# Building a convolution's diagonal weights on VectorE, and gating the first loads of a hybrid decoder trunk

## The chip, the cores and the metric

The kernel runs on 8 cores of one Trainium2 chip, two dies of four cores each. Every core runs the same program on its own part of the batch, and no core waits for another. A core has five engines with a queue of instructions each: TensorE (PE in the profile; its weight loads are PEld), VectorE (DVE), ScalarE (ACT), GpSimd (POOL) and SyncE (SP). Each queue runs in order; an instruction that waits for a semaphore holds everything behind it on its engine. Engines read and write SBUF, TensorE writes to PSUM, and DMA engines move data between HBM and SBUF. In this program SyncE issues the plain DMAs, and GpSimd those that turn float32 weights into bfloat16 on the way.

The metric is the device time in microseconds (us) of the slowest core, the median of several runs.

## The reference

One step of a four-layer decoder trunk with a prompt of 8 x 2048 tokens and a sample group of 128 x 4 tokens, 1024 features wide. Every layer is half a SwiGLU feed-forward (width 2816), a token mixer, and the other half feed-forward, each with an RMSNorm before and after:

```python
def trunk(x, ...):
    h = x
    for i in range(DEPTH):
        g = norm_g[i]
        f = swiglu(rmsnorm(h, g[0]), ffn_w_in[i, 0], ffn_w_down[i, 0])
        h = h + FFN_HALF * rmsnorm(f, g[1])
        xm = rmsnorm(h, g[2])
        # mixer: i = 0 conformer_conv, 1 short_gated_conv, 2 chunk_gmlp, 3 multiscale_pool
        h = h + rmsnorm(m, g[3])
        f = swiglu(rmsnorm(h, g[4]), ffn_w_in[i, 1], ffn_w_down[i, 1])
        h = h + FFN_HALF * rmsnorm(f, g[5])
    return h, st_a, st_b, st_c, st_d

def conformer_conv(x, buf, w_in, conv_w, conv_b, ln_g, ln_b, w_out):
    a = x @ w_in                                          # (B, L, 2D)
    glu = a[..., :D_MODEL] * jax.nn.sigmoid(a[..., D_MODEL:])
    ext = jnp.concatenate([buf.astype(glu.dtype), glu], axis=1)
    c = depthwise_conv(ext, conv_w) + conv_b              # 31 taps per feature
    c = jax.nn.silu(layernorm(c, ln_g, ln_b))
    return c @ w_out, ext[:, -(CONV_A_WIDTH - 1):]
```

The states of the mixers are outputs too.

## The kernel before

A core takes one prompt sequence and 64 sample tokens (16 sequences of 4). It works in two groups of 1024 prompt tokens; the sample tokens belong to the first. Within a group a token tile is 128 tokens (the sample tile, tile 8, has 64), and tiles 0 to 2, 3 to 5 and 6 to 8 form three wide tiles of 384, 384 and 320 columns (256 in the second group) for the matmuls whose output has features on the partitions. The residual stream `h` stays in SBUF. Weights come as 608 slots of 128 x 2048 values through a ring of 16 slots (`w_pump`, line 755): GpSimd issues each load when a slot is free and the planner's cap `WS.cap` allows it.

The order of work is not written by hand. Python generators (`chain_first`, `ev`, `conv`, `setup`, ...) ask a planner (`Sched`) for TensorE time; the planner keeps a modelled clock for every engine and DMA queue (`Prog.op`, `Prog.dma`; `mb` is a transfer's size in the model), and appends each instruction to its engine's list when the model says that it would come. What the lists hold then runs on the chip in that order, with semaphores for all dependencies. So a change of the model's costs or due times moves instructions in the lists everywhere behind it.

*The start.* `load_x` (line 896) loads a token tile by a SyncE DMA. `chain_first` does this for each tile of the first group and then `pre`: ScalarE squares and sums (L85), VectorE adds epsilon (L87), GpSimd raises to the power -0.5 (`rstd`, L86 on POOL, 0.55 us), VectorE scales the tile by that and by the gain vector `gpre` (L88), TensorE transposes it (L84) and ScalarE or VectorE copies the transposes into `xn`. In the kernel before, the nine token loads and the first sixteen weight loads are all issued at once, in the first 10 us.

*Constants.* `setup` (line 1848) loads and builds what the mixers need: it starts at 60 us of the planner's clock. Among its steps is the load of `wmx` (the chunk mixer's matrices), which VectorE casts to bfloat16 (L89, 128x1024).

*Entry to the convolution.* `mixer_a` (line 1021) runs the GLU matmuls (L83, 16 of 384 columns for each of 8 feature blocks and wide tile), with the eviction by ScalarE (tanh) and VectorE (L88, out of PSUM). The 31 taps are applied as matmuls with diagonal weights of 32 x 32; four tiles of them, 128 x 2048 each, are products of a stack of unit matrices (`sstack`) and the taps (`wex`). `mkw` (line 1058) builds them, in each group, with `tensor_tensor` (L86) on GpSimd. At the same time the last token tile of the feed-forward before still has to go through `post` and `pre` (L86, L87, L88 on VectorE, pow on GpSimd), and TensorE's list has its transposes in the middle of the GLU matmuls. Copies of shifted rows (L89, 32x1136) and DMAs prepare the input of the convolution.

Nearly every instruction is recorded in a helper (`_CALL`, lines 82 to 92; DMAs at line 242), so the profile's line numbers name the kind of operation: L83 matmul, L84 transpose, L85 activation, L86 tensor_tensor, L87 tensor_scalar, L88 scalar_tensor_tensor, L89 copy, L90 memset, L91 affine_select.

Of the kernel before, what the change touches and what calls it, by code (L numbers as in the profile page):

```python
# [25 lines left out]
SLOT_EL = 2048  # L26
# [76 lines left out]
class Prog:  # L103
# [124 lines left out]
    def dma(self, q, pairs, key, reads=(), writes=(), mb=None, transpose=False):  # L228
        deps = self._deps(reads, writes)
        self._emit_waits(q, deps)  # L230
        sk = ('d', key)
        if sk not in self.semh:
            self.semh[sk] = self.stack.enter_context(self.nc.semaphore("ds_%d" % len(self.semh)))
            self.dcount[sk] = 0
        sem = self.semh[sk]
        start = self._start(q, deps)
        for out, in_ in pairs:
            self.dcount[sk] += 16
            if transpose:
                self.streams[q].append(lambda e, out=out, in_=in_, sem=sem: e.dma_start(out=out, in_=in_, transpose=True).then_inc(sem, 16))  # L240
            else:
                self.streams[q].append(lambda e, out=out, in_=in_, sem=sem: e.dma_start(out=out, in_=in_).then_inc(sem, 16))  # L242
            start += 0.55 if q == 'pool' else 0.65
        self.efree[q] = start
        if mb is None:
            mb = 0.3
        if q == 'pool':
            d = max(start + 1.2, self.dfree[q]) + mb / 0.2
        else:
            shared = self.dfree['pool'] > start + 1.0  # L250
            d = max(start + 1.2, self.dfree[q]) + mb / (0.1 if shared else 0.2)
            if shared:
                self.dfree['pool'] += mb / 0.2
        self.dfree[q] = d
        tok = (sk, self.dcount[sk])
        self.tend[tok] = d + 0.8
        self._record(tok, reads, writes)
        return tok
# [332 lines left out]
def build_program():  # L591
# [37 lines left out]
    with contextlib.ExitStack() as st:  # L629
# [106 lines left out]
        class WS:  # L736
            nxt = 0
            free = list(range(RING))
            slot = {}
            cap = 2  # L740

# [12 lines left out]

        def w_pump():
            while WS.nxt < min(len(plan), WS.cap) and WS.free:
# [6 lines left out]
                if kind == 'cast':  # L763
                    p.dma('pool', [(A.at(slot_off(k), [SLOT_EL], BF16), wst[arg])], ('w', s), writes=[('ws', s)], mb=1.0)
                elif kind == 'raw':
# [129 lines left out]

        def load_x(g_, t):
            src = xs[:, :] if t.idx == 8 else xp[g_ * GP + t.idx * 128:g_ * GP + (t.idx + 1) * 128, :]
            return p.dma('sp', [(h[0:t.P, t.idx, :], src)], ('x', t.idx), writes=[('h', t.idx)], mb=0.5)

        def chain_first(g_, t, after, hook):  # L900
            if after is not None:
                yield Flag(after)
            tok = load_x(g_, t)
            S.set(('xl', t.idx))
            if hook is not None:
                hook()
            yield p.t(tok)
            yield from pre(t, gpre, 'gpre', 0, 'pe')

# [120 lines left out]
        def mixer_a(k, g_, nts, taus, nextlane):  # L1030
# [6 lines left out]
            def init():  # L1037
# [12 lines left out]
                p.dma('pool', [(exts[:, :, 0:30, :].rearrange("p c r s -> p c (r s)"), saT[:, :, :])], 'saT', writes=['exts_st'], mb=2.0)  # L1050
                yield p.rt_r(['exts_st'])
                for c in range(8):
# [7 lines left out]
            def mkw():  # L1060
                for i in range(4):
                    yield Flag(('slot', (g_, 'W', i)))
                    off = lent_open((g_, 'W', i), [('W', i)])
                    wv.append(A.at(off, [64, 32], BF16))
                    tok = p.op('pool', I.tensor_tensor(out=wv[i], in0=sstack.unsqueeze(1).broadcast_to([128, 64, 32]),
                                                      in1=wex[:, i * 64:(i + 1) * 64].unsqueeze(2).broadcast_to([128, 64, 32]), op=ALU.mult),
# [787 lines left out]
        def setup():  # L1854
# [10 lines left out]
            k = yield from grab(P_TMP)  # L1865
            tok = p.dma('sp', [(tmp[k], wmx[:, :, :].rearrange("p a b -> p (a b)"))], 'wmx', writes=[('tmp', k)])
            yield p.t(tok)
            tok = p.op('dve', I.tensor_copy(out=wmT.rearrange("p a b -> p (a b)"), in_=tmp[k]), reads=[('tmp', k)], writes=['wmT'])
            P_TMP.give(k)
            yield p.t(tok) + 2.0  # L1870
            tok = aff(wmT, ALU.is_ge, 0.0, 0, [[0, 8], [1, 128]], -1, ['wmT'])
            tok2 = p.dma('sp', [(TC.rearrange("p a b -> p (a b)"), cbs[0:1, :].partition_broadcast(128))], 'cbs', writes=['TC'])
            yield max(p.t(tok), p.t(tok2))

# [18 lines left out]
            tok = p.dma('sp', [(M[0:64, 512:1024], ws4[:, :, :].rearrange("p a b -> p (a b)"))], 'ws4', writes=[mid])  # L1893
            yield p.t(tok)
            p.op('dve', I.memset(M[0:64, 0:64], 0.0), writes=[mid])
# [104 lines left out]

        def cap(n):
            def f():
                WS.cap = max(WS.cap, n)
                w_pump()
            return f

        taus = groups[0][0]
        load_gain(gpre, 'gpre', 0)
        hooks = {0: cap(2), 2: cap(4), 4: cap(6), 6: cap(9), 8: cap(10 ** 9)}
        for t in taus:  # L2010
            S.spawn(chain_first(0, t, ('xl', t.idx - 1) if t.idx else None, hooks.get(t.idx)))
        S.spawn(setup(), 60.0)
        start(0)
# [91 lines left out]
```

## Time and profile before

| what | value |
|---|---|
| three runs | 4714.99, 4820.31, 4714.24 us; median 4714.99 |
| profiled execution | 4714.75 us, span 4713.2 us on core 7 |
| spans of the eight cores | 4700.4 to 4713.2 us |
| TensorE busy | 4614.4 us, 98% of the span |
| VectorE, ScalarE, GpSimd busy | 38%, 27%, 14% |
| granted TensorE clock, mean | 0.994 of full speed |
| chain of work that ended last | 93% TensorE, 2% VectorE, 1% each issue, DMA, SyncE, ScalarE |

One of the three runs is 2% longer than the others; it fell into a slower state of the chip that any kernel shows at times, and such runs are left out of comparisons. The profile is of the slowest core. All times in the rows below count from the first instruction of that core. A row's idle time stands in square brackets with what ended it; only TensorE's idle time is lost time here, since TensorE is the engine that is nearly always busy.

### The profile page before, as it was taken

Reading aid. Unit: us, or ns where it says so; the run is one execution under the profiler, and the core shown is the slowest. Engines: PE = TensorE matmul, PEld = TensorE weight load, DVE = VectorE, ACT = ScalarE, POOL = GpSimd, SP = SyncE. Lnnn points to the kernel's source line nnn. Section 1 sums busy time; section 2 is a strip of 40 time slices with the busy share of each in tenths; the row PEclk is TensorE's granted clock in tenths of the full one; section 3 lists DMA queues with packets and bytes.
Section 4 is the critical chain, followed back from the end, with each engine's and each line's share of the span. In section 5 each row is a group of like instructions: output and inputs, shape, how many; then the busy total and the mean of one; then the engine's idle time right before and its main releaser. Section 6 shows DMA issues by size and latency. Waiting matters only on the chain.

```text
span 4713.2 us, 83008 instructions; the slowest of 8 cores (4700.4 to 4713.2 us)
## 1 busy us (share of the span) xinstructions
PE 4614.4 (98%) x30510; PEld 2719.1 (58%) x30510; DVE 1767.7 (38%) x3074; ACT 1290.4 (27%) x2496; POOL 644.5 (14%) x1110
## 2 busy tenths in 40 slices
PE   7998999999999999999999989999999999999999
PEld 4555656556555555565646466565665655656564
DVE  3257232364232452326232374222633226232522
ACT  2125222233121431215121243122332225121421
POOL 2121110011010120102010211010110102010210
PEclk9999999999999999999999999999999999999999
DMA  8335636264353453534556246263642626435371
GB/s 171 60 69 113 117 67 118 50 108 84 61 105 66 89 97 62 114 63 80 101 127 111 54 79 121 54 117 57 115 83 55 122 50 123 81 72 104 54 123 41
DMA packets 228859, 416.67 MB, mean 88 GB/s; under 512 B 115103, under 2 KB 137887, under 8 KB 228446
## 3 DMA queue, kind: packets, MB, share of 16 engines
q0 software_dynamic: 88592, 319.79, 39.1%
q1 hardware_dynamic: 139870, 91.56, 8.2%
q8 instruction: 252, 4.13, 0.4%
q14 instruction: 145, 1.19, 0.1%
HBM read 682.92 MB, written 12.71 MB: 148 GB/s over the span
## 4 chain that ended last, share of the span: by engine, by line
PE 93%; DVE 2%; issue 1%; DMA 1%; SPq 1%; ACT 1%; POOL 0%; DVEq 0%; ACTq 0%; POOLq 0%
PE ps L83 92%; DVE big L88 1%; PE ps L84 1%; SPq L242 1%; ACT big L85 1%; DVE big L86 1%; DMA big<-xp 1%; DMA big<-wmx 1%; DVE big L89 1%; DVE big L87 0%; DMA big<-big 0%; POOL big L86 0%; DVEq L167 0%; POOL big L90 0%; POOL big L242 0%
## 5 line engine op out<-in xcount | busy, mean ns | idle before, releaser
L83 PE MATMUL ps<-big 128*128 128x384 bf16 (+6 forms) x29758 | 4581.3, 322 | 49.1 <-DVE big L86 15.0
L83 PEld LDWEIGHTS ps<-big 128*128 128x128 bf16 (+1 forms) x29758 | 2675.6, 99 | 1922.3 <-issue 139.2
L85 ACT ACTIVATE big<-ps 128x384 f32<-128x384 f32 (+4 forms) x1525 | 879.9, 580 | 2913.9 <-PE ps L83 2780.3
L86 DVE TENSOR_TENSOR big<-ps,big 128x384 bf16<-128x384 f32 (+7 forms) x1374 | 856.1, 623 | 1869.2 <-PE ps L83 1852.2
L88 DVE SCALAR_TENSOR_TENSOR big<-big 128x1024 bf16<-128x1024 f32 (+8 forms) x555 | 595.6, 1078 | 192.5 <-POOL big L86 128.5
L242 POOL DMA_DIRECT2D big<-wst x608 | 326.7, 540 | 2493.4 <-PE ps L83 2313.4
L86 POOL TENSOR_TENSOR big<-big 128x1 f32<-128x1 f32 (+1 forms) x442 | 298.2, 676 | 1518.6 <-DVE big L87 1346.8
L85 ACT ACTIVATE big<-big 128x1024 bf16<-128x1024 f32 (+5 forms) x452 | 348.2, 786 | 452.2 <-DVE big L88 312.3
L87 DVE TENSOR_SCALAR big<-big 128x1 f32<-128x1 f32 (+4 forms) x463 | 84.8, 184 | 749.3 <-ACT big L85 736.3
L84 PE MATMUL ps<-big 128*128 128x128 bf16 (+1 forms) x752 | 56.4, 219 | 40.0 <-DVE big L88 31.9
L89 DVE COPY big<-big 32x1136 bf16<-32x1136 bf16 (+2 forms) x229 | 82.8, 361 | 13.0 <-PE ps L83 4.3
L84 PEld LDWEIGHTS ps<-big 128*128 128x128 bf16 (+1 forms) x752 | 46.3, 99 | 61.6 <-issue 53.5
L86 DVE TENSOR_TENSOR big<-big 128x384 bf16<-128x384 f32 (+12 forms) x112 | 61.2, 555 | 9.0 <-ACT big L85 3.0
L85 ACT ACTIVATION_READ_ACCUMULATOR big<-ps 128x1 f32 (+1 forms) x221 | 42.9, 194 | 0.0
L86 DVE TENSOR_TENSOR big<-big,ps 128x1024 f32<-128x1024 f32 (+1 forms) x36 | 40.6, 1129 | 3.5 <-PE ps L83 1.5
L88 DVE SCALAR_TENSOR_TENSOR big<-big,ps 128x384 bf16<-128x384 f32 (+1 forms) x64 | 28.5, 445 | 35.0 <-PE ps L83 32.0
L85 ACT ACTIVATION_READ_ACCUMULATOR big<-big 128x1 f32 (+1 forms) x221 | 41.5, 188 | 0.0
L85 ACT ACTIVATE big<-ps,big 128x256 bf16<-128x256 f32 (+1 forms) x72 | 32.1, 452 | 33.8 <-PE ps L83 32.6
L87 DVE TENSOR_SCALAR big<-ps,big 128x256 f32<-128x256 f32 (+1 forms) x72 | 31.8, 458 | 22.7 <-ACT big L85 22.0
L88 DVE SCALAR_TENSOR_TENSOR big<-ps,big 128x384 f32<-128x384 f32 (+2 forms) x64 | 31.2, 507 | 23.0 <-PE ps L83 19.2
L91 POOL TENSOR_SCALAR_AFFINE_SELECT big<-big 128x64 bf16<-128x64 bf16 (+7 forms) x50 | 12.5, 257 | 48.4 <-DVE big L90 22.5
L85 ACT ACT_TABLE_LOAD x5 | 6.4, 1283 | 14.4 <-DMA big<-xp 10.3
(9 smaller groups left out, 21.1 us busy)
## 6 DMA issues: line engine op xcount, KB each, us to landing
big<-wst POOLq DMA_DIRECT2D x608, 512.0 KB, 7.7
big<-gains SPq DMA_DIRECT2D x52, 512.0 KB, 11.2
big<-xp SPq DMA_DIRECT2D x16, 512.0 KB, 9.7
yp<-big SPq DMA_DIRECT2D x16, 512.0 KB, 4.0
big<-big SPq DMA_DIRECT2D x64, 71.0 KB, 2.5
big<-big SPq DMA_DIRECT2D x64, 70.8 KB, 2.6
big<-big SPq DMA_DIRECT2D x48, 64.0 KB, 2.4
big<-dwx SPq DMA_DIRECT2D x4, 512.0 KB, 4.4
```

Source lines behind the costliest of these rows:

```text
L83: 'matmul': lambda e, *a, **k: e.matmul(*a, **k),
L84: 'transpose': lambda e, *a, **k: e.transpose(*a, **k),
L85: 'activation': lambda e, *a, **k: e.activation(*a, **k),
L86: 'tensor_tensor': lambda e, *a, **k: e.tensor_tensor(*a, **k),
L87: 'tensor_scalar': lambda e, *a, **k: e.tensor_scalar(*a, **k),
L88: 'scalar_tensor_tensor': lambda e, *a, **k: e.scalar_tensor_tensor(*a, **k),
L89: 'tensor_copy': lambda e, *a, **k: e.tensor_copy(*a, **k),
L91: 'affine_select': lambda e, *a, **k: e.affine_select(*a, **k),
L242: self.streams[q].append(lambda e, out=out, in_=in_, sem=sem: e.dma_start(out=out, in_=in_).then_inc(sem, 16))
```

## The change

The product of `mkw` moves from GpSimd to VectorE. At the start, weight loads are no longer issued at once: the cap begins at 0; when tiles 1, 4 and 7 have been loaded the cap rises to 2, 4 and 7 and the first of the new weight loads waits for that tile (`reads`); after tile 7 the cap is lifted. Token tiles 3 and 6 wait for weight slots 0 and 2 to land, and the gain vector is loaded after tile 0. The planner's model of the two DMA queues sharing bandwidth is changed, `setup` starts at 105 instead of 60 us of its clock, sizes are given for two constants, and 6 or 8 us of modelled slack are added behind four loads.

```diff
@@ -247,10 +247,10 @@
         if q == 'pool':
             d = max(start + 1.2, self.dfree[q]) + mb / 0.2
         else:
-            shared = self.dfree['pool'] > start + 1.0
-            d = max(start + 1.2, self.dfree[q]) + mb / (0.1 if shared else 0.2)
-            if shared:
-                self.dfree['pool'] += mb / 0.2
+            d = max(start + 1.2, self.dfree[q])
+            m1 = min(mb, max(0.0, 0.1 * (self.dfree['pool'] - d)))
+            d += m1 / 0.1 + (mb - m1) / 0.2
+            self.dfree['pool'] += m1 / 0.2
@@ -737,7 +737,7 @@
-            cap = 2
+            cap = 0
@@ -752,7 +752,7 @@
-        def w_pump():
+        def w_pump(reads=()):
...
-                    p.dma('pool', [(A.at(slot_off(k), [SLOT_EL], BF16), wst[arg])], ('w', s), writes=[('ws', s)], mb=1.0)
+                    p.dma('pool', [(A.at(slot_off(k), [SLOT_EL], BF16), wst[arg])], ('w', s), reads=reads, writes=[('ws', s)], mb=1.0)
@@ -893,18 +893,31 @@
-        def load_x(g_, t):
+        def load_x(g_, t, reads=()):
             src = xs[:, :] if t.idx == 8 else xp[g_ * GP + t.idx * 128:g_ * GP + (t.idx + 1) * 128, :]
-            return p.dma('sp', [(h[0:t.P, t.idx, :], src)], ('x', t.idx), writes=[('h', t.idx)], mb=0.5)
-
-        def chain_first(g_, t, after, hook):
-            if after is not None:
-                yield Flag(after)
-            tok = load_x(g_, t)
+            return p.dma('sp', [(h[0:t.P, t.idx, :], src)], ('x', t.idx), reads=reads, writes=[('h', t.idx)], mb=0.5)
+
+        FIRST = {1: (0, 2), 4: (2, 4), 7: (4, 7)}
+
+        def chain_first(g_, t):
+            reads = ()
+            if t.idx in (3, 6):
+                key = ('slot', (g_, 'fi', 0, 0, t.idx // 3 - 1, 0))
+                yield Flag(key)
+                reads = [slot_of(key[1])]
+            elif t.idx:
+                yield Flag(('xl', t.idx - 1))
+            tok = load_x(g_, t, reads)
+            if t.idx == 0:
+                load_gain(gpre, 'gpre', 0)
             S.set(('xl', t.idx))
-            if hook is not None:
-                hook()
             yield p.t(tok)
+            if t.idx in FIRST:
+                WS.cap = FIRST[t.idx][1]
+                w_pump([('h', t.idx)])
+                if t.idx == 7:
+                    WS.cap = 10 ** 9
+                    w_pump()
             yield from pre(t, gpre, 'gpre', 0, 'pe')
@@ -1048,7 +1061,7 @@
-                yield p.rt_r(['exts_st'])
+                yield p.rt_r(['exts_st']) + 8.0
@@ -1062,7 +1075,7 @@
-                    tok = p.op('pool', I.tensor_tensor(out=wv[i], in0=sstack.unsqueeze(1).broadcast_to([128, 64, 32]),
+                    tok = p.op('dve', I.tensor_tensor(out=wv[i], in0=sstack.unsqueeze(1).broadcast_to([128, 64, 32]),
@@ -1863,14 +1876,14 @@
-            tok = p.dma('sp', [(tmp[k], wmx[:, :, :].rearrange("p a b -> p (a b)"))], 'wmx', writes=[('tmp', k)])
-            yield p.t(tok)
+            tok = p.dma('sp', [(tmp[k], wmx[:, :, :].rearrange("p a b -> p (a b)"))], 'wmx', writes=[('tmp', k)], mb=0.5)
+            yield p.t(tok) + 6.0
...
@@ -1998,18 +2011,10 @@
-        load_gain(gpre, 'gpre', 0)
-        hooks = {0: cap(2), 2: cap(4), 4: cap(6), 6: cap(9), 8: cap(10 ** 9)}
         for t in taus:
-            S.spawn(chain_first(0, t, ('xl', t.idx - 1) if t.idx else None, hooks.get(t.idx)))
-        S.spawn(setup(), 60.0)
+            S.spawn(chain_first(0, t))
+        S.spawn(setup(), 105.0)
```

Three pieces of the engines' lists show what this moves. GpSimd at the start; `big` is all of SBUF, `wst` the weight stream, 128x1 the pow of a tile's norm, and a name in brackets is the semaphore waited for (ds_7 and ds_12 are the loads of tiles 1 and 4). Before:

```order
L242 DMA big<-wst 128x2048 x16
L86 TENSOR_TENSOR big<-big 128x1 [waits es_dve] x8
L86 TENSOR_TENSOR big<-big 64x1 [waits es_dve]
L242 DMA big<-wst 128x2048 [waits ds_7,es_pe]
L242 DMA big<-wst 128x2048 [waits ds_8,es_pe]
```

Now:

```order
L86 TENSOR_TENSOR big<-big 128x1 [waits es_dve]
L242 DMA big<-wst 128x2048 [waits ds_7]
L242 DMA big<-wst 128x2048
L86 TENSOR_TENSOR big<-big 128x1 [waits es_dve] x3
L242 DMA big<-wst 128x2048 [waits ds_12]
L242 DMA big<-wst 128x2048
L86 TENSOR_TENSOR big<-big 128x1 [waits es_dve] x3
L242 DMA big<-wst 128x2048 [waits ds_17]
L242 DMA big<-wst 128x2048 x11
```

The sixteen weight loads went from ahead of all nine pow operations to two, two and twelve between them, each lot behind a token tile.

SyncE's list at the same time; ds_9 and ds_14 are the landings of weight slots 0 and 2, `xp` the prompt's tokens. Now:

```order
L242 DMA big<-xp 128x1024
L242 DMA big<-gains 128x1024
L242 DMA big<-xp 128x1024 x2
L242 DMA big<-xp 128x1024 [waits ds_9]
L242 DMA big<-xp 128x1024 x2
L242 DMA big<-xp 128x1024 [waits ds_14]
L242 DMA big<-xp 128x1024
L242 DMA big<-xs 64x1024
```

Before, the gain load came first and the nine token loads followed without a wait.

VectorE at the entry to the convolution in the first group; 64x1024 belongs to the sample tile, 128x384 out of `ps` (PSUM) to the GLU, 32x1136 to the shifted rows. Before:

```order
L90 MEMSET big 128x8x30
L90 MEMSET big 128x8x2
L87 TENSOR_SCALAR big<-big 64x1
L86 TENSOR_TENSOR big<-ps,big 64x1024
L88 SCALAR_TENSOR_TENSOR big<-big,ps 128x384
L88 SCALAR_TENSOR_TENSOR big<-big 64x1024
L88 SCALAR_TENSOR_TENSOR big<-big,ps 128x384
L87 TENSOR_SCALAR big<-big 64x1
L88 SCALAR_TENSOR_TENSOR big<-big,ps 128x384
L88 SCALAR_TENSOR_TENSOR big<-big 64x1024
L88 SCALAR_TENSOR_TENSOR big<-big,ps 128x384
L89 COPY big<-big 32x1136 x6
```

Now:

```order
L86 TENSOR_TENSOR big<-ps,big 64x1024
L86 TENSOR_TENSOR big<-big 128x2048
L88 SCALAR_TENSOR_TENSOR big<-big,ps 128x384
L88 SCALAR_TENSOR_TENSOR big<-big 64x1024
L88 SCALAR_TENSOR_TENSOR big<-big,ps 128x384
L86 TENSOR_TENSOR big<-big 128x2048
L88 SCALAR_TENSOR_TENSOR big<-big,ps 128x384
L87 TENSOR_SCALAR big<-big 64x1
L88 SCALAR_TENSOR_TENSOR big<-big,ps 128x384
L89 COPY big<-big 32x1136 x2
L88 SCALAR_TENSOR_TENSOR big<-big 64x1024
L86 TENSOR_TENSOR big<-big 128x2048
```

One product (128x2048) stands just ahead of the first row shown and its memsets; the second, third and fourth stand among the sample tile's steps and the evictions. On TensorE the GLU matmuls ahead of that tile's transposes went from 72 to 88. Elsewhere in the convolution some evictions, copies and scalings change places; before and behind the mixer the lists are nearly the same.

## Rows read from the trace of the kernel before

**Rows 1.** The page, part 1: busy us (share of the span) xinstructions.

```profile
PE 4614.4 (98%) x30510; PEld 2719.1 (58%) x30510; DVE 1767.7 (38%) x3074; ACT 1290.4 (27%) x2496; POOL 644.5 (14%) x1110
```

**Rows 2.** TensorE's waits: who <- releaser: us in total, times, longest us.

```profile
PE ps L84 <- DVE big L88: 31.9, 6, 15.3
...
PE ps L83 <- DVE big L88: 11.5, 6, 5.4
```

**Rows 3.** Timeline of the start: start us, us, engine, instruction, xcount [idle before <-releaser].

```profile
10.34 1.28 ACT L85 ACT_TABLE_LOAD   x1 [10.34 <-DMA big<-xp]
...
15.29 1.01 PE L84 MATMUL ps<-big 128*128 128x128 bf16 x8 [15.29 <-DVE big L88]
...
27.31 5.46 PE L83 MATMUL ps<-big 128*128 128x384 bf16 x24 [1.26 <-ACT big L85]
...
33.05 5.36 PE L83 MATMUL ps<-big 128*128 128x384 bf16 x32
...
56.92 0.40 PE L84 MATMUL ps<-big 64*128 64x64 bf16 x8
```

**Rows 4.** Landing: tokens 0:60 us, weights 0:12, weights 100:700, tokens 2380:2450.

```profile
DMA to landing us min/median/max: 8.8/21.8/34.3
...
DMA to landing us min/median/max: 13.8/47.0/73.2
...
DMA to landing us min/median/max: 5.0/7.5/17.6
...
DMA to landing us min/median/max: 3.4/4.1/4.3
```

**Rows 5.** Timeline, 58 to 85 us, around the constant wmx.

```profile
58.45 0.70 SPq L242 DMA_DIRECT2D big<-wmx  x1
...
83.40 0.69 DVE L89 CAST big<-big 128x1024 bf16<-128x1024 f32 x1 [9.24 <-DMA big<-wmx]
...
84.70 55.37 PE L83 MATMUL ps<-big 128*128 128x320 bf16 x354 [7.52 <-DVE big L86]
```

**Rows 6.** Windows: stretch, us, busy per engine (x), clock, DMA share, GB/s.

```profile
84.70:88.20 3.50, 3.50 (x13) 1.91 (x14) 0.57 (x2) 0.00 (x0) 1.17 (x2) 0.50 1.09 219
315.10:320.30 5.20, 5.15 (x23) 2.69 (x24) 4.49 (x10) 0.60 (x1) 0.00 (x0) 0.50 0.80 200
2699.10:2702.80 3.70, 3.69 (x13) 1.82 (x14) 1.99 (x3) 1.15 (x2) 3.70 (x3) 0.54 1.07 223
2718.90:2723.30 4.40, 4.38 (x17) 2.27 (x18) 0.56 (x1) 0.00 (x0) 0.00 (x0) 0.61 0.00 0
...
420.00:440.00 20.00, 19.38 (x214) 10.24 (x212) 19.45 (x32) 17.41 (x36) 5.62 (x11) 1.00 0.67 134
```

**Rows 7.** Timeline, first group, entry to the convolution.

```profile
293.42 8.89 PEld L83 LDWEIGHTS ps<-big 128*128 128x128 bf16 x56 [0.41 <-issue]
...
294.87 1.21 DVE L86 TENSOR_TENSOR big<-ps,big 64x1024 f32<-64x1024 f32 x1
...
302.57 11.35 POOL L86 TENSOR_TENSOR big<-big 128x2048 bf16<-128x2048 f32 x4
302.92 0.55 DVE L88 SCALAR_TENSOR_TENSOR big<-big,ps 128x384 bf16<-128x384 f32 x1 [0.30 <-ACT big L85]
...
306.84 8.16 DVE L88 SCALAR_TENSOR_TENSOR big<-big 64x1024 bf16<-64x1024 f32 x1 [3.37 <-POOL big L86]
...
315.15 0.58 PE L84 MATMUL ps<-big 64*128 64x64 bf16 x8 [8.77 <-DVE big L88]
```

**Rows 8.** Timeline, second group, the same place.

```profile
2692.93 5.94 DVE L89 COPY big<-big 128x240 bf16<-128x240 bf16 x1 [2.30 <-PE ps L83]
...
2699.11 9.64 PE L83 MATMUL ps<-big 128*128 128x384 bf16 x48 [2.38 <-DVE big L88]
...
2710.99 0.61 PE L84 MATMUL ps<-big 128*128 128x128 bf16 x8 [2.24 <-DVE big L88]
...
2718.92 6.29 PE L83 MATMUL ps<-big 128*128 128x384 bf16 x29 [2.12 <-DVE big L88]
```

More of the change, by code:

```diff
@@ L1871, in setup @@
             tok = aff(wmT, ALU.is_ge, 0.0, 0, [[0, 8], [1, 128]], -1, ['wmT'])
-            tok2 = p.dma('sp', [(TC.rearrange("p a b -> p (a b)"), cbs[0:1, :].partition_broadcast(128))], 'cbs', writes=['TC'])
-            yield max(p.t(tok), p.t(tok2))
+            tok2 = p.dma('sp', [(TC.rearrange("p a b -> p (a b)"), cbs[0:1, :].partition_broadcast(128))], 'cbs', writes=['TC'], mb=0.5)
+            yield max(p.t(tok), p.t(tok2)) + 6.0
             def fn(b):
@@ L1893, in setup @@
             tok = p.dma('sp', [(M[0:64, 512:1024], ws4[:, :, :].rearrange("p a b -> p (a b)"))], 'ws4', writes=[mid])
-            yield p.t(tok)
+            yield p.t(tok) + 6.0
             p.op('dve', I.memset(M[0:64, 0:64], 0.0), writes=[mid])
@@ L1999, in start @@
             S.spawn(lane())
[L2001 to L2005, printed above, removed]
         taus = groups[0][0]
-        load_gain(gpre, 'gpre', 0)
-        hooks = {0: cap(2), 2: cap(4), 4: cap(6), 6: cap(9), 8: cap(10 ** 9)}
         for t in taus:
-            S.spawn(chain_first(0, t, ('xl', t.idx - 1) if t.idx else None, hooks.get(t.idx)))
-        S.spawn(setup(), 60.0)
+            S.spawn(chain_first(0, t))
+        S.spawn(setup(), 105.0)
         start(0)
```

## The prediction, made before the change was run

> **What bounds the kernel now.** I read the page first: TensorE is busy 98% of the span [rows 1], so only its idle time and its slow stretches can be won, and the other engines matter only where they hold it up. The table of who waited for whom gives TensorE's idle time by releaser [rows 2]: 31.9 us before transposes that VectorE's L88 released and 11.5 us before matmuls, 5.4 us of it in one piece. The timeline then shows where these lie. Three places hold nearly everything that the change touches:
>
> - The start. The first feed-forward matmul begins at 27.31 us, and the transposes of the last token tile at 56.92 us [rows 3].
> - One wait at 77 to 84.70 us: VectorE stands 9.24 us at the cast of the constant `wmx`, whose load was issued at 58.45 us and needed 24.86 us; behind the cast the PSUM evictions queue up, and TensorE stands still for 7.52 us [rows 5].
> - The entry to the convolution, once per token group. In the first group GpSimd builds the diagonal weights in about 3.6 us each (11.35 us for three of them and a small operation between), and in that time a VectorE operation on 64x1024 takes 8.16 us, where one of that size took 1.21 us just before; TensorE then waits 8.77 us for the transposes of the last tile [rows 7]. In the second group a copy of 240 columns takes 5.94 us, and TensorE waits 2.38, 2.24 and 2.12 us [rows 8].
>
> After such a wait the granted clock is at its lower level, 1.2 GHz: 0.50 from 84.7 to 88.2 us and from 315.1 to 320.3 us, 0.54 and 0.61 in two stretches of the second group [rows 6]. The time lost is the length times what is missing to 1: 1.75, 2.6, 1.7 and 1.7 us.
>
> **The sum.** It is made against the profiled execution, 4714.75 us (span 4713.2), which is 0.2 us from the median of the three runs, 4714.99. The shown core is the slowest.
>
> *The constants.* In the new program the setup is queued later by the planner: 22 evictions of 384 and 11 of 320 columns stand ahead of the cast on VectorE, against 11 and 5. An eviction of 384 columns belongs to 16 matmuls, half of the row of 32 that took 5.36 us [rows 3], 2.7 us; one of 320 columns, 2.25 us. 22 x 2.7 + 11 x 2.25 = 84 us after the first matmul, so the cast is reached at about 105 us. Nothing holds the load itself back: on SyncE's queue it stands behind the same gain load as before, so it should land near 83 us, as now. The wait goes with 20 us to spare, and its slow clock with it: 7.5 + 1.75 = **9.3 us won**. The 6 us of planner's slack in front of the later setup steps only move small operations on VectorE and GpSimd; cost 0, hidden under matmuls that no longer wait for them.
>
> *The convolution's entry.* Removed: four products per group on GpSimd. Added: the same four on VectorE. No VectorE row of this shape exists; 1024 float32 columns take 1.21 us [rows 7], so 2048 take about 2.4 us, 9.7 us per group. That row is the nearest, the same operation on the same engine; the bounds of one are its 1.21 us and GpSimd's 3.6 us. What of it is on the path? From the order, with durations of before: in the first group product 1 runs while VectorE waits for the last down matmul. Products 2 and 3 stand between the last tile's steps. I put those in line: scale 295.0 to 296.1, product 2 to 298.5, eviction 299.1, residual 300.4, eviction 301.0, product 3 to 303.4, eviction and small steps to 305, the copies to 306, the normalised tile to 307.2, transposes ready at about 307.3. TensorE reaches them after 88 matmuls of 0.168 us, 14.7 us from 293.4 [rows 7], at 308.1, because the new order puts 88, not 72, ahead of them. The margin is under 1 us, so I charge 2 us per group for what I have not seen. In the first group 8.77 + 2.6 - 2 = **9.4 us won**; in the second, where the three waits sum to 6.74 and the clock to 3.4, 10.1 - 2 = **8.1 us won**. What VectorE gains against its 9.7 us: 6.9 us of the stretched operation in the first group, and 3.37 us that it stood idle for GpSimd [rows 7].
>
> That VectorE is held up by GpSimd is in the rows: the operation with two SBUF operands was stretched, while one with an operand in PSUM took its usual 0.55 us at 302.92, inside the same GpSimd stretch [rows 7]. The Trainium skill, "SBUF — State Buffer", section "Who interferes with whom", says that a VectorE instruction with two SBUF inputs and a GpSimd instruction that reads SBUF exclude each other for the whole length of whichever came first. The trace agrees; but the rule speaks against this change too, and what it would do here is the third rival.
>
> *The start.* The sum of the work up to the last tile's transposes is the same, 144 matmuls of 384 columns and nine sets of transposes; only when they can run changes. Token tiles no longer share the DMA engines with sixteen weight loads. Then they took 8.8 us to 34.3 us to land; alone they take 4.1 us [rows 4], and each further 512 KB about 2.4 us at 219 GB/s [rows 6]. So tile 0 lands at about 5.2 us, the gain at 7.6, tiles 1 and 2 at 10.0 and 12.4. From landing to VectorE's scaling of the tile and the transposes the first tile needs 6 us; after that ScalarE and VectorE, not the loads, set the pace, and the first matmul comes at about 20.5 us, 6.8 us earlier than now. Then the added waits bite. GpSimd's queue waits for tile 1, tile 4 and tile 7 before weights 0, 2 and 4; SyncE's waits for weight 0 and weight 2 before tiles 3 and 6. Behind GpSimd's waits stand the pow operations of the tiles' norms, behind SyncE's the other tiles, and later the constants. A weight load on a calm queue takes 7.5 us [rows 4]. Weight 0: 10.0 + 7.5 = 17.5 us, in time. Tile 3, with weight 1 in the way: 17.6 + 4.1 + 2.4 = 24.1; tiles 4 and 5 at 26.5 and 28.9. Weight 2: 34.1 us, about when the transposes of tile 5 end. Tile 6: 40.7, tile 7: 43.1, weight 4: 50.7 us, needed at about 50.4. TensorE stands some 4 us around the transposes of tiles 3 to 5, then runs 112 matmuls and three sets of transposes, 20.4 us, to about 54.5 against 56.92 now: **2.5 us won**. Bounds: 6.8 us, if no gate binds, and a loss, second rival.
>
> Sum: 4714.75 - 9.3 - 9.4 - 8.1 - 2.5 = **4685 us**, 0.6% less than before. With other work in the convolution merely reordered, I put its later waits at their old sum.
>
> **Rivals.**
>
> 1. *VectorE becomes the bound in the convolution.* For: it is busy 19.45 of 20 us at 420 to 440 us [rows 6], so products at the entry could come out again at its end, and the margin above is thin. Against: the stretched operations give back about as much as the products cost. If all 9.7 us per group end on the path, the two entries give 11.4 - 9.7 = 1.7 and 10.1 - 9.7 = 0.4 us, and the time is 4714.75 - 9.3 - 2.5 - 2.1 = **4701 us**.
> 2. *The gates at the start starve TensorE* (slower than before). The chain is tile 1, weight 0, tile 3 to 5, weight 2, tile 6 and 7, weight 4. If each hand-off costs what loads cost under load, 13.8 us for a weight and 21.8 us for the tiles behind it [rows 4], then weight 0 lands at 23.8, tile 4 at 45.6, weight 2 at 59.4, tile 7 at 81.2 and weight 4 at 95 us, 44.6 us after it is needed. On top of the forecast that is 4714.75 - 29.3 + 44.6 = **4730 us**. It decides in favour of slower as soon as weight 4 lands 29.3 us after its use, at 80 us. Against: the loads of this chain are few and mostly alone on the engines, which is the case of 4.1 and 7.5 us.
> 3. *The products hold up GpSimd's pow.* The mechanism of rows 7 turned round: a pow that stands behind a product waits up to 2.4 us, twice per group, and the clock falls once, 1.7 us; 6.5 us per group in place of my 2 us. That gives 4685 + 9 = **4694 us**. The rule cited above from the Trainium skill is the one by which this would happen. In my line only the first pow of each group meets a product, and there an eviction stands behind it anyway.
> 4. *The convolution's end gets shorter too.* VectorE's L88 held TensorE up to 5.4 us in one piece there [rows 2]; if the new order spreads that and its like in the second group, 10 us more: **4675 us**.
> 5. *The wait on `wmx` stays*, because its load slips as well: 4685 + 9.3 = **4694 us**. Against: 20 us of margin.
>
> **How the numbers follow.** The forecast has a chance of 0.58, rival 1 0.17, rival 2 0.04, rival 3 0.08, rival 4 0.10, rival 5 0.03. The forecast by itself covers 4677 to 4693: 4 us each way for the start, which is met gate by gate within 1 us, and 2 us for each entry. The range takes in rivals 1, 3, 4 and 5, 4672 to 4702; it leaves out rival 2 and the tails, under 0.2. A measurement of this kernel tells about 2%, 94 us, from no change; all cases lie inside, so within 2% gets 0.97, faster 0.02, slower 0.01.
>
> **What would show it.** The start: first matmul near 20.5 us, last transposes near 54.5 us, weight 4 landing near 51 us. The constants: no VectorE wait on `wmx`, no lower clock near 80 us. The entry: no VectorE operation over 3 us, the products at 2.4 us, no TensorE wait over 2 us before the last tile's transposes. I am wrong if a TensorE wait of over 5 us stands at one of the three places, or if those after 390 us grow by as much as the entries shrink.

## The result, and the profile after

The changed kernel takes 4685.46 us (median of six runs), against 4718.9 us for six runs of the kernel before. Its profiled execution has a span of 4684.5 us on core 2, before 4713.2 on core 7. The ratio of the times is 0.9931, 95% interval 0.9916 to 0.9947: 0.7% less, which the interval tells from no change, but under the 2% that counts as faster here, and within 1 us of the forecast. Some executions are slower, with a lower granted clock on some cores; the ratios and lowest times below leave them out, and the medians over cores leave out the cores concerned (4 and 5 of g1, 0 and 1 of g2, 4 to 7 of i3).

The parts do not all agree with the forecast as well as the sum does. TensorE's busy time and its waits on core 2, against [rows 1, 2]:

```profile
PE 4599.8 (98%) x30333; PEld 2718.0 (58%) x30502; DVE 1764.9 (38%) x3076; ACT 1295.3 (28%) x2501; POOL 622.3 (13%) x1102
```

```profile
PE ps L84 <- DVE big L88: 14.9, 3, 11.6
...
PE ps L83 <- DVE big L86: 10.5, 8, 4.0
...
PE ps L83 <- DMA big<-big: 6.7, 2, 4.7
...
PE ps L83 <- DVE big L88: 0.6, 2, 0.4
```

The lines of L86 and of the DMA in the kernel before:

```profile
PE ps L83 <- DVE big L86: 15.0, 6, 7.5
...
PE ps L83 <- DMA big<-big: 3.6, 2, 2.6
```

The two lines of [rows 2], 31.9 and 11.5 us, are 14.9 and 0.6 us now (11.6 of the 14.9 is the time before the first transpose). The 7.5 us that hung on `wmx` [rows 5] have left the line of L86. A wait on a DMA in the convolution has grown.

**The entry, first group**, TensorE and then VectorE and GpSimd, against [rows 7]:

```profile
285.73 15.46 PE L83 MATMUL ps<-big 128*64 128x512 bf16 x92
301.12 0.40 PE L84 MATMUL ps<-big 64*128 64x64 bf16 x8
...
284.06 2.29 DVE L86 TENSOR_TENSOR big<-big 128x2048 bf16<-128x2048 f32 x1
...
297.40 0.56 DVE L88 SCALAR_TENSOR_TENSOR big<-big,ps 128x384 bf16<-128x384 f32 x1 [0.81 <-PE ps L83]
298.06 0.90 DVE L89 COPY big<-big 32x1136 bf16<-32x1136 bf16 x2
298.99 1.28 DVE L88 SCALAR_TENSOR_TENSOR big<-big 64x1024 bf16<-64x1024 f32 x1
300.19 2.28 DVE L86 TENSOR_TENSOR big<-big 128x2048 bf16<-128x2048 f32 x1
...
289.81 2.19 POOL L86 TENSOR_TENSOR big<-big 64x1 f32<-64x1 f32 x1
```

The operation that took 8.16 us takes 1.28. The last tile's transposes follow the matmuls without a wait; their operand was ready at 300.27 us, 0.85 us ahead. A product takes 2.28 us on VectorE. The last row is the third rival's mechanism: a pow of 0.55 us becomes 2.19 us beside a product; TensorE did not wait for it.

**The entry, second group**, against [rows 8]: the copy of 240 columns takes 0.22 us, not 5.94, and the waits of 2.38, 2.24 and 2.12 us are gone.

```profile
2674.72 0.22 DVE L89 COPY big<-big 128x240 bf16<-128x240 bf16 x1
...
2688.75 0.61 PE L84 MATMUL ps<-big 128*128 128x128 bf16 x8
```

**The low clocks** of [rows 6] are gone in the first group (first two rows, same columns), and in the second group the granted clock is 1.00 from 2670 to 2690 us, around the entry. The third row shows one that is left, around a wait of 4.03 us in the convolution; over the cores 13.7 us between 330 and 1000 us run at the lower clock, before 10.2:

```profile
84.70:88.20 3.50, 3.50 (x26) 2.37 (x25) 0.56 (x1) 0.93 (x2) 0.00 (x0) 1.00 1.02 142
301.10:306.30 5.20, 5.20 (x39) 3.24 (x39) 4.80 (x9) 1.47 (x3) 0.00 (x0) 1.00 1.17 194
...
378.30:385.20 6.90, 4.56 (x88) 3.88 (x92) 5.25 (x13) 3.02 (x6) 1.64 (x2) 0.51 0.84 152
```

**The start**, against [rows 3]:

```profile
10.20 1.28 DVE L88 SCALAR_TENSOR_TENSOR big<-big 128x1024 bf16<-128x1024 f32 x1 [2.23 <-DMA big<-gains]
...
21.96 2.72 PE L83 MATMUL ps<-big 128*128 128x384 bf16 x8 [1.26 <-ACT big L85]
...
25.41 6.38 PE L83 MATMUL ps<-big 128*128 128x384 bf16 x24 [0.73 <-ACT big L85]
...
29.50 1.11 POOL L242 DMA_DIRECT2D big<-wst  x2
...
30.59 0.49 ACT L85 ACTIVATE big<-ps 128x384 f32<-128x384 f32 x1 [4.16 <-PE ps L83]
30.98 1.05 ACT L85 ACTIVATE big<-big 128x1024 bf16<-128x1024 f32 x1
...
34.76 0.61 PE L84 MATMUL ps<-big 128*128 128x128 bf16 x8 [2.52 <-DVE big L87]
...
36.91 0.97 PE L84 MATMUL ps<-big 128*128 128x128 bf16 x8 [1.54 <-DVE big L88]
...
47.05 6.40 POOL L242 DMA_DIRECT2D big<-wst  x12
...
58.57 0.39 PE L84 MATMUL ps<-big 64*128 64x64 bf16 x8
```

The first feed-forward matmul comes 5.3 us earlier than in [rows 3], the last tile's transposes 1.7 us later. Over the eight cores their median is 56.9 us, before 56.5: nothing is won.

To compare all kernels, three stretches of the trace, each a median over the cores of the profiled run, in us. A: from the start to the sample tile's first down matmul of the first layer. B: from there to that tile's first layer norm matmul (one column) behind the convolution's taps, near 443 us; the expectation of h1 calls this point the next feed-forward, which comes later. C: from the start of its last down matmuls (the end of the first group, near 2445 us before) to TensorE's end; it holds the second group's convolution. The last column is the fastest run.

| kernel | A | B | C | TensorE's end | lowest time |
|---|---|---|---|---|---|
| before | 282.6 | 160.4 | 2253.0 | 4698.3 | 4714.2 |
| b0, base: before with plain copies | 281.8 | 161.1 | 2253.0 | 4699.2 | 4712.9 |
| g1, products | 282.0 | 165.7 | 2237.7 | 4688.0 | 4701.6 |
| g2, constants | 274.5 | 160.7 | 2253.4 | 4690.8 | 4706.6 |
| g4, memsets on GpSimd | 282.2 | 158.3 | 2252.8 | 4694.7 | 4711.7 |
| h1, products and queue model | 280.3 | 149.0 | 2239.9 | 4670.7 | 4687.9 |
| h2, gates and queue model | 285.3 | 161.8 | 2255.2 | 4702.3 | 4717.5 |
| i1, all but the gates | 272.3 | 150.1 | 2242.0 | 4667.3 | 4681.1 |
| after | 274.7 | 150.3 | 2242.4 | 4668.7 | 4683.0 |
| i2, after with plain copies | 275.5 | 150.3 | 2240.6 | 4668.8 | 4683.2 |
| h3, no SyncE gates | 268.8 | 149.8 | 2239.8 | 4660.6 | 4674.4 |
| i3, h3 and earlier weights | 270.3 | 150.2 | 2240.1 | 4662.3 | 4679.1 |
| h4, products twice | 276.0 | 161.2 | 2237.5 | 4675.5 | 4691.6 |

Of the change's gain, A gives 7.9 us, B 10.1 and C 10.6; of the 29.6 us at TensorE's end, 1.0 lies between B and C.

### The profile page after: what moved, and what is told of

It reads as the page before. It is cut to its first block, busy times and chain, and to the rows that moved or that the text cites. A ratio compares the mean times of both kernels' runs of the same rounds, so it can differ in the third digit from the quotient of the medians.

```text
span 4684.5 us, 82830 instructions; the slowest of 8 cores (4674.8 to 4684.5 us)
## 1 busy us (share of the span) xinstructions
PE 4599.8 (98%) x30333; PEld 2718.0 (58%) x30502; DVE 1764.9 (38%) x3076; ACT 1295.3 (28%) x2501; POOL 622.3 (13%) x1102
## 4 chain that ended last, share of the span: by engine, by line
PE 94%; DVE 2%; issue 1%; ACT 1%; DMA 1%; SPq 0%; POOL 0%; DVEq 0%; ACTq 0%; POOLq 0%
PE ps L83 93%; DVE big L88 1%; PE ps L84 1%; ACT big L85 1%; DVE big L86 1%; SPq L242 0%; DVE big L89 0%; DMA big<-xp 0%; DVE big L87 0%; DMA big<-gains 0%; DMA big<-big 0%; POOL big L86 0%; DVEq L167 0%; ACTq L167 0%; ACTq L269 0%
## 5 line engine op out<-in xcount | busy, mean ns | idle before, releaser
L83 PE MATMUL ps<-big 128*128 128x384 bf16 (+6 forms) x29589 | 4564.6, 321 | 49.5 <-ACT big L85 10.9
L86 DVE TENSOR_TENSOR big<-ps,big 128x384 bf16<-128x384 f32 (+7 forms) x1374 | 855.3, 623 | 1879.6 <-PE ps L83 1861.4
L88 DVE SCALAR_TENSOR_TENSOR big<-big 128x1024 f32<-128x1024 f32 (+8 forms) x555 | 585.9, 1060 | 184.5 <-POOL big L86 118.8
L86 POOL TENSOR_TENSOR big<-big 128x1 f32<-128x1 f32 (+2 forms) x434 | 274.5, 634 | 1511.5 <-DVE big L87 1346.5
L85 ACT ACTIVATE big<-big 128x1024 bf16<-128x1024 f32 (+6 forms) x453 | 349.2, 786 | 446.9 <-DVE big L88 306.5
L86 DVE TENSOR_TENSOR big<-big 128x384 bf16<-128x384 f32 (+13 forms) x120 | 79.5, 671 | 16.6 <-POOL big L91 9.3
L84 PE MATMUL ps<-big 128*128 128x128 bf16 (+1 forms) x744 | 56.0, 219 | 25.3 <-DVE big L88 14.9
L87 DVE TENSOR_SCALAR big<-ps,big 128x256 f32<-128x256 f32 (+1 forms) x72 | 32.4, 460 | 27.2 <-ACT big L85 26.6
L86 DVE TENSOR_TENSOR big<-big,ps 128x1024 f32<-128x1024 f32 (+1 forms) x36 | 40.7, 1130 | 3.1 <-PE ps L83 1.0
(9 smaller groups left out, 17.5 us busy)
```

Of the source, the lines that this page charges most:

```text
L83: 'matmul': lambda e, *a, **k: e.matmul(*a, **k),
L84: 'transpose': lambda e, *a, **k: e.transpose(*a, **k),
L85: 'activation': lambda e, *a, **k: e.activation(*a, **k),
L86: 'tensor_tensor': lambda e, *a, **k: e.tensor_tensor(*a, **k),
L87: 'tensor_scalar': lambda e, *a, **k: e.tensor_scalar(*a, **k),
L88: 'scalar_tensor_tensor': lambda e, *a, **k: e.scalar_tensor_tensor(*a, **k),
```

## The experiments

**Two bases.** b0 and i2 stand for the kernels before and after.

```diff
-  dma('sp', [(xn[:, :, t.sl], xmb[k][0:P, :])], ..., transpose=True)
+  dma('sp', [(xn[:, :, t.sl], xmb[k][0:P, :].rearrange("p (c t) -> p c t", c=8))], ...)
```

> The kernel before, except that the 93 DMAs that transpose a token tile within SBUF are plain copies of the same size (the transposition is left out, the lists of all engines stay in their order). It is the base for g1, g2 and g4, which have the same copies. Expected: 4710 to 4720 us, since no wait of the three places hangs on such a transfer: 8.8 us wait and a VectorE operation stretched to 8.2 us at the entry to the first convolution, 7.5 us wait near 77 us. Rival: the transposing DMAs load the DMA engines and hold back weights, then 10 us or more are won here.

> The changed kernel whole, with plain copies for the transposing DMAs: the base for h3, h4, i1 and i3. Theory: the copies change nothing, 4682 to 4687 us, last tile's transposes at 55 to 59 us, first down matmul of the sample tile at 273 to 277 us. Rival: the copies give 3 us or more, and h3's 4675 us is partly theirs.

Ratios to before 0.9987 (0.9937 to 1.0037) and 0.9926 (0.9911 to 0.9942). Both bases stand within 1 us of their originals in every stretch but one, i2's C, 1.8 us less.

**g1, the products alone.**

```diff
-  tok = p.op('pool', I.tensor_tensor(out=wv[i], in0=sstack..., in1=wex...))
+  tok = p.op('dve', I.tensor_tensor(out=wv[i], in0=sstack..., in1=wex...))
```

> b0 with one edit: VectorE builds the four diagonal weight tiles of each group, the rest of the change undone. Theory (the stretched operations at the entry were VectorE and GpSimd in each other's way): the 8.8 us wait before the last tile's transposes falls below 1.5 us, no VectorE operation at either entry takes over 3 us, and the two entries win about 9 and 11 us: about 20 us less than b0. The 7.5 us wait for wmx near 77 us stays. Rival (the products only change places, and 10 us more of VectorE come out at the convolution's end): within 3 us of b0.

Lowest time 4701.6 us, 11 under b0; ratio 0.9974 (0.9944 to 1.0004). C gives 15.3 us, but B is 4.6 us longer. In the first group the transposes came without a wait, and from the first down matmul to the first tap matmul of the convolution 13.6 us were won; behind it more was lost, for TensorE's idle time from there to the end of B went from 9.1 to 22.5 us. TensorE and SyncE's queue on core 0:

```profile
382.91 4.57 PE L83 MATMUL ps<-big 128*32 128x256 bf16 x42 [1.30 <-issue]
396.93 5.22 PE L83 MATMUL ps<-big 128*32 128x256 bf16 x128 [9.45 <-DMA big<-big]
...
315.83 64.39 SPq L242 DMA_DIRECT2D big<-big  x48
381.66 0.35 SPq L242 DMA_DIRECT2D o_sa_n<-big  x1
384.13 56.00 SPq L242 DMA_DIRECT2D big<-big  x49
```

The eight DMAs of shifted rows of the last feature block start at 384.13 us, the first of them lands at 396.39, and TensorE waits 9.45 us for them. So theory and rival each held for one group. What ended SyncE's waits in front of those DMAs, 380 to 386 us:

```profile
SPq L167 <- PE ps L83: 1.9, 1, 1.9
SPq L167 <- ACT big L85: 1.4, 1, 1.4
```

The second is the store of the sample state (`o_sa_n`), issued at 381.66; the first, which came later (384.08), is TensorE's release of their buffer.

**g2, the constants alone.**

```diff
-  S.spawn(setup(), 60.0)
+  S.spawn(setup(), 105.0)        # with 6.0 of slack behind wmx, cbs and ws4, mb=0.5
```

> b0 with the constants' part alone: setup starts at 105 of the planner's clock, sizes for the two constants, 6 us of slack. Theory: the 7.5 us wait of TensorE at 77 to 85 us and the 1.8 us of half clock behind it go, 6 to 9 us less than b0; the convolution keeps its 8.8 us wait. Rival (a later setup makes another constant late): a new wait of over 4 us at 85 to 250 us, time within 3 us of b0.

A gives 7.3 us, B and C nothing; no TensorE wait over 1 us between the start and the entry. Lowest time 4706.6 us; the ratio, 0.9985 (0.9958 to 1.0012), can't tell 6 us.

**g4, GpSimd busy without reading SBUF.**

```diff
-  tok = p.op('pool', I.tensor_tensor(out=wv[i], in0=sstack..., in1=wex...))
+  for _ in range(2):
+      tok = p.op('pool', I.memset(wv[i], 0.0), ..., cost=0.93)
```

> b0 with each product on GpSimd replaced by two memsets of the same 128x2048 tile, so that GpSimd works at the same places for about as long, but reads nothing from SBUF; the diagonal weights are left out (zeros); the lists of the other four engines are those of b0. If it is GpSimd's reading of SBUF that holds up VectorE's two-operand operation: the 8.16 us operation takes about 1.3 us, the wait before the last tile's transposes falls from 8.8 to 2 to 4 us, the 240-column copy of the second group falls from 5.9 to under 1 us, and 9 to 16 us are won against b0. Rival (any work on GpSimd, or the order alone, makes the stretch): the operation stays within 1 us of 8.2 us and the time within 3 us of b0.

Core 7, VectorE, GpSimd and TensorE at the first entry, then the copy of the second:

```profile
304.02 1.28 DVE L88 SCALAR_TENSOR_TENSOR big<-big 64x1024 bf16<-64x1024 f32 x1 [3.46 <-POOL big L86]
...
305.87 7.59 DVE L89 COPY big<-big 32x1136 bf16<-32x1136 bf16 x6
...
303.87 7.82 POOL L90 MEMSET big<- 128x2048 bf16 x4
...
305.45 0.39 PE L84 MATMUL ps<-big 64*128 64x64 bf16 x8 [1.98 <-DVE big L88]
...
315.72 2.72 PE L83 MATMUL ps<-big 128*128 128x384 bf16 x8 [4.57 <-DVE big L88]
...
2679.64 1.55 DVE L89 COPY big<-big 128x240 bf16<-128x240 bf16 x1 [2.30 <-PE ps L83]
```

The operation with two SBUF operands takes 1.28 us although GpSimd is as busy. So it is the products that stretch it, not any work on GpSimd, and what the memsets lack is the reading of SBUF. But the time fell by 1 us at its lowest (ratio to before 1.0012, 0.9985 to 1.0038) and by 4.5 us at TensorE's end, not 9 to 16, and C did not change. The copy of 240 columns takes 1.55 us, against 5.94 beside a product and 0.22 in the changed kernel; under 1 was expected. The copies in bfloat16 were stretched by the memsets: six of 32x1136 took 7.59 us (0.90 us for two when GpSimd is idle), evictions stood behind them, and TensorE waited 4.57 us. VectorE and GpSimd meet in two ways, and only the first was in the forecast. The section cited in the prediction, "Who interferes with whom" of the Trainium skill's "SBUF — State Buffer", names both: the two-input operation conflicts with a GpSimd instruction that reads SBUF, not with one that only writes it, and copies can enter modes that conflict with GpSimd altogether. Both agree with these rows.

**h1, products and queue model.**

```diff
-  shared = self.dfree['pool'] > start + 1.0
-  d = max(start + 1.2, self.dfree[q]) + mb / (0.1 if shared else 0.2)
+  d = max(start + 1.2, self.dfree[q])
+  m1 = min(mb, max(0.0, 0.1 * (self.dfree['pool'] - d)))
+  d += m1 / 0.1 + (mb - m1) / 0.2
```

> g1 (products on VectorE) plus the planner's new model of two DMA queues that share bandwidth, nothing else of the change; plain copies for the transposing DMAs as in b0. In g1 the first group won 13.5 us at the entry and gave all of it back in the convolution, where TensorE waited 7.8 to 9.5 us on the copies of shifted rows of the last feature block; from the sample tile's first down matmul to that of the next feed-forward it took 161 to 168 us, b0 161, the changed kernel 150. Theory: the queue model alone decides that; it orders the last block's copies earlier on SyncE (ahead of the store of the sample state): that stretch takes 150 to 153 us, no wait on a DMA over 5 us in it, and the time is 8 to 14 us under g1, about 4691 us. Rival: it is the later setup or the 8 us slack ahead of the tap states; then the stretch stays above 159 us and the time within 3 us of g1's 4702.

The theory held: B is 149.0 us, 16.7 less than in g1, and the two lowest times are 4687.9 and 4688.1 us. SyncE's queue and TensorE on core 0:

```profile
309.00 72.67 SPq L242 DMA_DIRECT2D big<-big  x56
381.78 0.58 SPq L242 DMA_DIRECT2D o_sa_n<-big  x1
...
379.26 6.16 PE L83 MATMUL ps<-big 128*32 128x256 bf16 x136 [4.29 <-DVE big L86]
385.58 2.54 PE L83 MATMUL ps<-big 128*128 128x512 bf16 x11 [0.16 <-issue]
```

56 shift DMAs now precede the store, not 48; the last block's are out by 381.7 us, and the wait of 9.45 us is gone, though one of 4.29 us on VectorE stands nearby. What ended SyncE's waits from 370 to 386 us:

```profile
SPq L167 <- DVE big L88: 7.0, 1, 7.0
SPq L167 <- PE ps L83: 3.0, 1, 3.0
```

The last block's DMAs waited for VectorE's eviction, at 375.14 us by the trace, and no longer for TensorE at 384.08 as in g1; the release by TensorE concerns a later transfer here. So what let them start sooner is TensorE's list, which the model also moved and which frees the buffer earlier; the theory did not have this. Whether the place of the store counts too is open: in g1 the eight DMAs stood behind it, and the first landed 12.3 us after its issue, shortly before the store (397.12 us); here the first landed after 6.8 us. The two were not tried apart.

**h2, the start's gates and the queue model.**

```diff
+  FIRST = {1: (0, 2), 4: (2, 4), 7: (4, 7)}      # chain_first, load_x, w_pump as in the change
```

> b0 with the start's gates (weights behind token tiles 1, 4, 7; tiles 3 and 6 behind weights 0 and 2; gain after tile 0) and the queue model; products stay on GpSimd, setup at 60, no slack. Theory: the start wins nothing although the first feed-forward matmul begins 5 us earlier: last tile's transposes at 56 to 58 us, against 55.9 in b0; and the queue model alone wins nothing in the convolution, whose entry keeps the 8.8 us wait: 4710 to 4718 us. Rival: transposes at 54 us and 2 to 3 us won. Second rival: the queue model is worth 8 us or more in the first group even with the products on GpSimd, about 4704 us.

A is 3.5 us longer, with the first matmul at 20.7 us and the last transposes at 56.9; part of it is the wait for `wmx`, now 9.21 us on core 0:

```profile
85.26 15.01 PE L83 MATMUL ps<-big 128*128 128x384 bf16 x85 [9.21 <-DVE big L86]
```

B is 161.8: without the products on VectorE the queue model wins nothing. Ratio 1.0027 (0.9993 to 1.0061).

**i1, everything but the gates.**

```diff
+  hooks = {0: cap(2), 2: cap(4), 4: cap(6), 6: cap(9), 8: cap(10 ** 9)}   # loads as before the change
```

> The whole change without its gates at the start: token and weight loads are all issued at once as before, gain first; products on VectorE, later setup, slack and queue model stay (plain copies for the transposing DMAs as in b0). Theory (the gates of the change lose what their early loads win): first feed-forward matmul at 24 to 27 us, last tile's transposes at 55 to 57 us as in b0 and no later than with the gates, first down matmul of the sample tile at 272 to 275 us; 4680 to 4686 us, no slower than the full change. Rival (the start was worth its forecast of 2.5 us or more, hidden elsewhere): 4687 to 4692 us.

Lowest 4681.1 us, first matmul at 24.7, transposes at 55.1, A 272.3, 3.2 us less than in i2, which has the gates: they cost a little.

**h3, no SyncE gates.**

```diff
-  if t.idx in (3, 6): yield Flag(key); reads = [slot_of(key[1])]
-  elif t.idx: yield Flag(('xl', t.idx - 1))
+  if t.idx: yield Flag(('xl', t.idx - 1))
```

> The changed kernel (plain copies for the transposing DMAs) without SyncE's two gates: all token tiles are loaded one behind the other, the weight loads still wait for tiles 1, 4 and 7. Theory (the gates of tiles 3 and 6 cost what the early start won): tile 8 lands before 35 us instead of 45, its transposes come at 53 to 55 us instead of 56.8, and 2 to 3 us are won: 4682 to 4684 us against 4685.5. Rival (the weights or the half clock bind, not the tiles): the first matmul comes later by 3 us or more, the transposes stay at 56 to 58 us, 4684 to 4687 us.

4674.4 to 4675.3 us, ratio 0.9914 (0.9895 to 0.9934): under both kernels, and more than expected. The planner puts 88 matmuls ahead of the last transposes in place of 144, so those (42.8 us) don't compare; A does, and is 6.7 us under i2. What the gates did is in the DMA engines' busy tenths and GB/s of the first 40 us, in slices of 1 us, on core 2. The changed kernel:

```profile
DMA  0039987899971018997997699872000069999998
GB/s 0 0 61 311 320 102 41 135 164 352 315 254 41 0 16 143 201 111 74 197 172 86 160 373 299 360 320 111 0 0 0 0 98 209 160 160 193 160 164 295
```

And h3:

```profile
DMA  0079969979997999979999999999999999999799
GB/s 0 0 246 340 184 61 143 168 283 303 270 287 238 320 307 365 266 168 209 205 217 213 234 213 233 188 254 254 254 258 254 217 205 184 176 201 115 90 111 164
```

With both gates the DMA engines are nearly still at 12 to 15 us and stand still at 28 to 32 us, where SyncE waits for weights 0 and 2, which GpSimd, held by its own waits, issued only at 12.09 and 29.50 us; in h3 they never stand still once they have begun. TensorE's side adds up to the gain. Between its first feed-forward matmul and the end of A it is idle for 0.5 us in h3 and 5.7 in i2; nothing runs at the lower clock, against 3.4 us (1.7 lost); 6 of the first 32 matmuls run at half pace, against 20 (2.2 us). The first matmul itself comes 1.7 us later, at 23.2: in all 7.4 us, where A shows 6.7.

**i3, first weights one tile earlier.**

```diff
-  FIRST = {1: (0, 2), 4: (2, 4), 7: (4, 7)}
+  FIRST = {0: (0, 2), 4: (2, 4), 7: (4, 7)}
```

> h3 (no SyncE gates) with the first two weight loads behind token tile 0 instead of tile 1. In h3 weight 0 is issued at 12 us, lands at 22.2 and TensorE waits 2.2 us for it. Theory (the chain of weight 0 bounds the first matmul): it is issued near 5.5 us and lands at 15 to 19 us, that wait goes, 1 to 2 us less than h3: 4672 to 4675 us. Rival (token tiles 1 and 2 pay for it, landing 3 us later or more): transposes of tiles 1 and 2 later by as much, the first matmul no earlier than 22 us, 4674 to 4679 us.

Weight 0 lands at 17.7 us on core 0, but tile 2 at 15.4 instead of 14.0 and tile 3 at 20.3 instead of 15.4, and TensorE waits 6.64 us for a ScalarE activation before the first matmul, which comes at 25.6 us over the cores. ScalarE's list has the squares of tiles 3 and 4 ahead of that activation, the copy of tile 2's transposes, and they wait 3.79 and 2.99 us for their tiles:

```profile
24.62 1.06 ACT L85 ACTIVATE big<-big 128x1024 bf16<-128x1024 f32 x1 [2.99 <-DMA big<-xp]
```

A is 1.5 us longer, the lowest time 4679.1. That is the rival's result.

**h4, the products twice.**

> The changed kernel (plain copies for the transposing DMAs) with every diagonal product done twice on VectorE, 9.1 us more of VectorE work per group (4 x 2.28 us) at the entry. Theory (the products lie beside TensorE's work with under 1 us to spare): a wait of 3 to 6 us before the last tile's transposes in each group and evictions behind the products; 8 to 20 us more in all, 4693 to 4706 us. Rival (VectorE has room at the entry, the margin is wide): no wait over 2 us there, time within 3 us of 4685.

The edit repeats the product's line. 4691.6 to 4694.4 us, 8 more than i2. Not at the place expected: on core 3 the transposes follow the matmuls without a wait.

```profile
289.81 12.51 PE L83 MATMUL ps<-big 128*128 128x384 bf16 x76
302.26 0.41 PE L84 MATMUL ps<-big 64*128 64x64 bf16 x8
```

The planner spread the doubled products, and B grew by 10.9 us, about their 9.1, as did TensorE's idle time from the first tap matmul to the end of B (10.9 us in i2, 21.1 here); C is 3.1 us shorter. So the second group had room for them. That the first has none is not shown: in g1 a changed order alone lost as much there.

## Why the prediction was right, and where it was not

- *The constants* (9.3 us). Right: from the last tile's transposes to the first down matmul 8.5 us less over the cores, and g2 alone gives 7.3. `wmx` landed at 82.9 us, as forecast, and its cast came at 118 us, not 105, so the margin was wider.
- *The first entry* (9.4 us). The mechanism and the 2.4 us per product are right, and the margin of under 1 us too (0.85). But up to the first tap matmul 13.7 us were won (in part because 8 matmuls moved behind it), and B gives 10.1. The step "With other work in the convolution merely reordered, I put its later waits at their old sum" has no ground by itself: in g1 those waits ate all of it. What kept them near their old sum (8.8 us before, 10.9 after, to the end of B) is the queue model, which I had left at nothing. Neither it (h2) nor the products (g1) win anything in B alone; together they win 12.1 (h1).
- *The second entry* (8.1 us). Mis-sized: C gives 10.6. The three waits and the low clocks, 10.1 us, went whole, so the charge of 2 us was too much here. The fourth rival's gain did not come: between the first and the last tap matmul of this group TensorE's idle time went from 13.3 to 11.3 us only. C also hangs on the order: with the products alone (g1) it gave 15.3, of which the queue model took back 2.2 (h1); why the whole change gives less still is not known.
- *The start* (2.5 us). Failed: nothing was won. The landings of weight 0, tile 3 and weight 2 were forecast within 2.5 us (19.7, 25.1 and 36.6 us against 17.5, 24.1 and 34.1). Weight 2 was issued 2.3 us after tile 4 landed, behind a pow in GpSimd's queue, and weight 4 at 47.05 us for the same reason, 3.2 us behind tile 7; but TensorE waited for neither. Its waits around the transposes of tiles 3 to 5, 2.52 and 1.54 us, are the 4 us forecast. What the step had wrong is the pace, for it put the matmuls at full speed. The 5.3 us by which they began earlier were mostly run at half pace: the first eight took 2.72 us and the next 24 took 6.38, where 24 took 5.46 in [rows 3], and 32 take 5.36 at full clock. ScalarE's evictions waited for them (4.16 us), and the square of tile 4, which had landed at 27.2 us, came at 30.98 behind such an eviction. Over the cores the first matmul came 5.2 us earlier; from there to the last transposes TensorE waited 4.9 us in place of 2.2, lost 1.7 us to a lower clock that was not there before, and about 1 us more to half pace. That is all that had been won. The second rival's direction was right (i1, h3), its size far off.
- That the sum came out within 1 us is luck: A gave 3.9 us less than its two terms, B 0.7 and C 2.5 more, and 1.0 came from outside these stretches.

## What to carry to other kernels

Where two engines hold each other up at SBUF, as VectorE and GpSimd did here, they should not both run long operations on a critical stretch. Move the long one to where the other engine's own work is already in line, and count both kinds of conflict, two-operand reads and copies. Where a planner sets the order, a changed cost is part of every saving: try each edit with and without the planner's, as g1, h2 and h1. Measure a gate on a load by what the DMA engines do meanwhile: here two queues that waited for each other's landings left them idle.

## What the runs showed that was not expected

Copies of bfloat16 within SBUF ran almost three times slower beside GpSimd memsets, which read nothing (7.59 us for six, against 0.90 for two). And behind the short waits of 2.52 and 1.54 us at the start, after 6.8 us at a granted clock of 1.00 of which TensorE was busy for 2.77, the changed kernel was granted half of it, 1.2 GHz, for 3.4 us. The first row below gives 1.00 too, although its matmuls ran at half pace (0.32 us each); which clock they had is not shown.

```profile
21.96:30.15 8.19, 7.46 (x23) 3.21 (x24) 1.12 (x3) 1.64 (x3) 1.15 (x3) 1.00 0.58 199
30.15:36.98 6.83, 2.77 (x28) 1.88 (x27) 4.04 (x6) 4.61 (x7) 1.56 (x3) 1.00 0.71 119
36.98:40.39 3.41, 3.41 (x17) 2.05 (x17) 0.00 (x0) 1.02 (x1) 0.00 (x0) 0.50 0.91 202
```

So this start, early but in pieces, paid for its pieces twice, in the waits and in the clock behind them.
